# Norms that write split inputs from the turned PSUM banks, and products of the next stage ahead of the last tile's turn

**Profiler page.** One profiled execution on the slowest core, in us unless ns is written; L12 is line 12 of the kernel. 1 busy time (PEld: TensorE's weight loads), 2 busy tenths in 40 slices (PEclk: granted clock), 3 DMA queues, 4 the chain that ended last, 5 costly groups with the idle time before them and its releaser, 6 DMA issues. The chain is left out here.

```text
span 3153.2 us, 36037 instructions
## 1 busy us (share of the span) xinstructions
PE 2830.7 (90%) x13418; PEld 2042.0 (65%) x13419; DVE 1623.9 (52%) x2435; ACT 1087.0 (34%) x1588; POOL 155.0 (5%) x171
## 2 busy tenths in 40 slices
PE   7877889999998899999985878999999999899982
PEld 6655767888777678887774566554656555366541
DVE  4864544444545444445846536751755455266413
ACT  4344543322315433223333231330534333144301
POOL 0530000000000000000003120000000000000002
PEclk9988989999999999999995878999999999999996
DMA  3110223444322222222220035999999899999994
GB/s 129 66 42 28 94 81 140 161 167 178 119 88 94 81 80 80 107 99 77 81 81 0 1 97 214 391 409 408 398 348 374 326 409 360 408 377 346 409 389 154
DMA packets 185235, 621.83 MB, mean 197 GB/s; under 512 B 9619, under 2 KB 15410, under 8 KB 184658
## 3 DMA queue, kind: packets, MB, share of 16 engines
q1 hardware_dynamic: 172176, 573.31, 47.7%
q10 hardware_dynamic: 10530, 37.02, 2.9%
q0 software_dynamic: 2304, 8.39, 0.7%
HBM read 577.54 MB, written 41.16 MB: 196 GB/s over the span
## 5 line engine op out<-in xcount | busy, mean ns | idle before, releaser
L88 DVE TENSOR_TENSOR unit_low<-unit_whole,unit_high 128x4096 fp32r<-128x4096 f32 (+3 forms) x71 | 284.7, 4010 | 157.7 <-ACT unit_high L85 155.1
L85 ACT ACTIVATE unit_high<-unit_whole 128x4096 fp32r<-128x4096 f32 (+2 forms) x65 | 225.7, 3472 | 348.2 <-PE psum L633 283.8
L633 PE MATMUL psum<-high_parts,unit_high 128*128 128x512 f32 x640 | 254.2, 397 | 9.0 <-DVE low_parts L88 9.0
L633 PE MATMUL psum<-low_parts,unit_high 128*128 128x512 f32 x640 | 251.8, 393 | 0.0
L633 PE MATMUL psum<-high_parts,unit_low 128*128 128x512 f32 x640 | 251.7, 393 | 0.0
L85 ACT ACTIVATE moe_w_high<-ring_slot 128x1024 fp32r<-128x1024 f32 x208 | 216.0, 1056 | 67.5 <-PE psum L3636 66.0
L3459 PE MATMUL psum<-ring_slot,hT 128*64 128x512 f32 x1008 | 223.8, 592 | 6.0 <-DMA ring_slot<-in_moe_w_gu 6.0
L633 PE MATMUL psum<-unit_high,hidden_high 128*128 128x512 f32 x512 | 199.6, 390 | 0.0
L633 PE MATMUL psum<-unit_high,hidden_low 128*128 128x512 f32 x512 | 199.3, 389 | 0.0
L633 PE MATMUL psum<-unit_low,hidden_high 128*128 128x512 f32 x512 | 199.2, 389 | 0.0
L3502 DVE TENSOR_SCALAR moe_glu<-psum 128x256 f32<-128x256 f32 x42 | 17.8, 424 | 328.2 <-PE psum L3465 236.4
(11 more groups left out here) (638 smaller groups left out, 5667.3 us busy)
## 6 DMA issues: line engine op xcount, KB each, us to landing
ring_slot<-in_moe_w_gu SPq DMA_DIRECT2D x102, 2048.0 KB, 16.0
unit_whole<-in_moe_w_gu SPq DMA_DIRECT2D x34, 2048.0 KB, 12.1
ring_slot<-in_moe_w_down SPq DMA_DIRECT2D x34, 2048.0 KB, 12.5
ring_last_slot<-in_moe_w_down SPq DMA_DIRECT2D x34, 2048.0 KB, 15.4
unit_whole<-in_w_up SPq DMA_DIRECT2D x16, 2048.0 KB, 7.6
unit_whole<-in_w_down SPq DMA_DIRECT2D x16, 2048.0 KB, 7.5
expert_rows<-zero_row ACTq DMA_DIRECT2D x15, 1536.0 KB, 5.3
unit_whole<-in_w_in SPq DMA_DIRECT2D x5, 2048.0 KB, 7.8
```

The lines of the kernel that those rows point to most:

```text
L85: return act.activation(self.high, self.whole, ACT.Copy)
L88: return dve.tensor_tensor(self.low, self.whole, self.high.bitcast(F32), ALU.subtract)
L633: ins = pe.matmul(bank, a, c, start=(i == 0 and m == 0), stop=(i == len(products) - 1 and m == len(parts) - 1))
```

**Old kernel.**

| what | value |
| --- | --- |
| device time, median of 3 runs | 3159.64 us (3158.92 to 3161.87) |
| span of the profiled execution | 3153.2 us |
| TensorE matmul busy | 2830.7 us, 90% |
| VectorE busy | 1623.9 us, 52% |
| ScalarE busy | 1087.0 us, 34% |
| mean granted TensorE clock | 0.936 |

**Task.**

```python
def rmsnorm(x, g):
    xf = x.astype(jnp.float32)
    y = xf * lax.rsqrt(jnp.mean(xf * xf, axis=-1, keepdims=True) + EPS)
    return (y * g.astype(jnp.float32)).astype(x.dtype)

def mlp(h, w_up, w_down):
    return jnp.square(jax.nn.relu(h @ w_up)) @ w_down

for i in range(DEPTH):
    h = rmsnorm(x, g_mix[i])
    mix = even_mixer(h, ...) if i % 2 == 0 else odd_mixer(h, ...)      # ends in y @ w_out
    x = x + mix
    x = x + cross_attn(rmsnorm(x, g_xattn[i]), rmsnorm(mem, g_mem[i]),
                       wq_x[i], wkv_x[i], gq_x[i], gk_x[i], wo_x[i])
    x = x + mlp(rmsnorm(x, g_mlp[i]), w_up[i], w_down[i])
# then the second block: rms_norm(x, norm_mix_g_2) @ w_in_2, four branches, experts
```

**Patch.** The normed tokens are held as high and low parts at a fixed place. A tile's norm multiplies by the gain before the turn, along the features, with the gain row broadcast by a DMA, and the two parts are written from the turned banks: ScalarE rounds both banks, VectorE subtracts both. At the end of cross output and of the MLP TensorE computes the next stage's first unit for tokens 0 to 255, two banks before and two after the turn of the last tile; the next stage computes columns 256 to 511 of those banks. At the end of the mixer output it computes the two key banks of cross attention. VectorE subtracts the next unit in four quarters between the tiles. The diff, cut to its core:

```diff
@@ Parts, Core @@
+        self.tokens = Parts(None, *(nc.alloc_sbuf_tensor_at(f"tokens_{name}", [P, KT, S], F32R, offset=at)[:, :, :]
+                                    for name, at in (("high", TOKENS_AT), ("low", TOKENS_AT + 4 * KT * S))))
+    def bank(self, n):
+        return self.psum[:, (self.ring_at + n) % MAIN_BANKS, :]
+    def rest_of_quarter(self, dve, u, q):
+        if u < len(self.units):
+            if q == 0:
+                dve.wait_ge(self.unit_rounded.sem, u + 1)
+            n = self.units[u].ktiles // 4
+            ins = self.unit(u)[:, n * q:n * q + n].rest(dve)
+            if q == 3:
+                ins.then_inc(self.unit_split.sem, 1)
@@ new helpers; MAIN_BANKS = 6, EARLY = S // 2 @@
+def main_bank(k, pe, products, width, n, first=0, inputs_split=False):
+    if n >= MAIN_BANKS:
+        pe.wait_ge(k.bank_free.sem, k.bank_free.at(n - MAIN_BANKS + 1))
+    bank = k.bank(n)[0:products[0][0].shape[-1], first:width]
+    for i, (lhsT, rhs) in enumerate(products):
+        if inputs_split:
+            pe.wait_ge(k.input_split.sem, k.input_split.at(i + 1))
+        ins = add_products(pe, bank, lhsT, rhs[:, first:width], i == 0, i == len(products) - 1)
+    ins.then_inc(k.bank_full.sem, 1)
+
+def early_banks(k, pe, u, n):
+    for b, (products, _) in enumerate(feature_banks(k, u, k.tokens[:, :, 0:EARLY])):
+        pe.wait_ge(k.bank_free.sem, k.bank_free.at(n + b - MAIN_BANKS + 1))
+        for i, (lhsT, rhs) in enumerate(products):
+            add_products(pe, k.bank(n + b)[:, 0:EARLY], lhsT, rhs, i == 0, i == KT - 1)
+        yield b
@@ TokenNorm, beside TileNorm (which the stage before the experts keeps) @@
+    def scale(self, dve, t):
+        dve.wait_ge(k.roots.sem, k.roots.at(t + 1))
+        dve.reciprocal(self.rstd[:, t:t + 1], self.rms[:, t:t + 1]).then_inc(k.rstd.sem, 1)
+        dve.wait_ge(k.rstd.sem, k.rstd.at(t + 1))
+        dve.scalar_tensor_tensor(out=self.y[:, t % 2, :], in0=x, scalar=self.rstd[:, t:t + 1], in1=gain,
+                                 op0=ALU.mult, op1=ALU.mult).then_inc(k.normalised.sem, 1)
+    def round(self, act, t):
+        for g in range(2):
+            act.wait_ge(k.turned.sem, k.turned.at(2 * t + g + 1))
+            act.activation(dst.high[:, 4 * g:4 * g + 4, :], self.turned_bank(g), ACT.Copy).then_inc(k.turned_odd.sem, 1)
+    def rest(self, dve, t):
+        for g in range(2):
+            dve.wait_ge(k.turned_odd.sem, k.turned_odd.at(2 * t + g + 1))
+            ins = dve.tensor_tensor(dst.low[:, 4 * g:4 * g + 4, :], self.turned_bank(g),
+                                    dst.high[:, 4 * g:4 * g + 4, :].bitcast(F32), ALU.subtract)
+        ins.then_inc(k.turned_even.sem, 1)
@@ mixer_out_and_norm (was out_and_norm with memory) @@
+                sp.dma_start(mem_gain[:, :], k.ins["g_mem"][i].partition_broadcast(P)).then_inc(k.small_loaded.sem, 16)
...
+                pe.wait_ge(k.unit_split.sem, keys + 1)
+                norm.saved(pe, FIRST - 1)
+                key_bank(0)
+                norm.turn(pe, FIRST + TT - 1)
+                key_bank(1)
...
                     if half == 1:
+                        k.rest_of_quarter(dve, keys, t)
+                        norm.scale(dve, FIRST + t)
                         if t >= 1:
+                            norm.rest(dve, FIRST + t - 1)
@@ cross_out_and_norm (was out_and_norm without memory); the end of mlp is changed in the same way @@
+                for n, (t, half, (products, width)) in enumerate(banks):
+                    main_bank(k, pe, products, width, n)
+                    if half == 1 and t >= 1:
+                        norm.turn(pe, t - 1)
+                pe.wait_ge(k.unit_split.sem, u + 2)
+                norm.saved(pe, 1)
+                for b in early_banks(k, pe, u + 1, len(banks)):
+                    if b == 1:
+                        norm.turn(pe, TT - 1)
...
+                    if half == 0:
+                        k.rest_of_quarter(dve, u + 1, t)
+                        continue
+                    norm.scale(dve, t)
+                    if t >= 1:
+                        norm.rest(dve, t - 1)
@@ mlp, its start; odd_mixer and second_projection are changed in the same way @@
-        inputs = parts_of(k, k.hT, ctx)
...
-                        for b, (products, width) in enumerate(feature_banks(k, u, inputs)):
-                            dense_bank(k, pe, products, width, start[u] + b, BANKS, u == first and b == 0)
+                        for b, (products, width) in enumerate(feature_banks(k, u, k.tokens)):
+                            main_bank(k, pe, products, width, start[u] + b, first=EARLY if u == first else 0)
...
-                for c in range(KT):
-                    inputs[:, c].round(act).then_inc(k.input_rounded.sem, 1)
...
-                for c in range(KT):
-                    dve.wait_ge(k.input_rounded.sem, k.input_rounded.at(c + 1))
-                    inputs[:, c].rest(dve).then_inc(k.input_split.sem, 1)
@@ CrossAttention @@
     def products(self, pe, u):
-        pe.wait_ge(k.unit_split.sem, u + 1)
-        for t, (products, _) in enumerate(token_banks(k, u, self.memory, tiles=MT)):
-            self.project(pe, t, products, 0 if t == 0 else None)
         pe.wait_ge(k.unit_split.sem, u + 2)
         for h, (products, _) in enumerate(feature_banks(k, u + 1, self.tokens)):
-            self.project(pe, MT + h, products, KT if h == 0 else None)
+            self.project(pe, MT + h, products)
     def on_scalar(self, act, u):
-        for c in range(KT):
-            act.activation(self.memory.high[:, c], self.memory.whole[:, c], ACT.Copy, scale=self.gain[:, c:c + 1])\
-               .then_inc(k.input_rounded.sem, 1)
         k.round_unit(act, u + 1)
-        for c in range(KT):
-            self.tokens[:, c].round(act).then_inc(k.input_rounded.sem, 1)
```

More of the change, by code:

```diff
@@ L28 @@
 HALF_K = 4
+MAIN_BANKS = 6
+EARLY = S // 2
+TOKENS_AT = 196544
 class Signal:
@@ L635, in dense_bank, with add_products @@
     ins.then_inc(k.bank_full.sem, 1)
+def add_products(pe, bank, lhsT, rhs, first, last):
+    parts = products_of(lhsT, rhs)
+    for m, (a, c) in enumerate(parts):
+        ins = pe.matmul(bank, a, c, start=(first and m == 0), stop=(last and m == len(parts) - 1))
+    return ins
+def main_bank(k, pe, products, width, n, first=0, inputs_split=False):
[13 more added lines that the diff above has]
+        yield b
 class TileNorm:
@@ L719, in out_and_norm, with memory_parts, token_tiles, mixer_out_and_norm @@
+def memory_parts(k, ctx):
+    return Parts(None, *(k.sb(name, [P, KT, MEM], F32R, ctx=ctx)[:, :, :] for name in ("memory_high", "memory_low")))
+def token_tiles(k, gain):
+    return [(k.x[:, t, :], gain, k.tokens[:, :, t * P:(t + 1) * P]) for t in range(TT)]
+def mixer_out_and_norm(k, i):
+    FIRST = MEM // P
     u = k.consumed
+    keys = u + 2
     with ExitStack() as ctx:
-        ready = isinstance(mixT, Parts)
-        mix = mixT if ready else parts_of(k, mixT, ctx)
-        memory = []
@@ L724, in out_and_norm @@
[L724 to L737, removed]
+        mix = parts_of(k, k.hT, ctx)
+        mem = k.nc.alloc_sbuf_tensor_at(f"mem_{i}", [P, FIRST, D], F32, offset=TOKENS_AT)
+        mem_gain = k.nc.alloc_sbuf_tensor_at(f"mem_gain_{i}", [P, D], F32, offset=TOKENS_AT + 4 * FIRST * D)
@@ new lines, in mixer_out_and_norm @@
+        gain = k.nc.alloc_sbuf_tensor_at(f"mixer_gain_{i}", [P, D], F32, offset=k.hT_at)
+        y = k.sb("tile_y", [P, 2, D], ctx=ctx)
+        norm = TokenNorm(k, y, ctx, [(mem[:, m, :], mem_gain[:, :], k.memory[:, :, m * P:(m + 1) * P]) for m in range(FIRST)]
+                         + token_tiles(k, gain[:, :]))
+        k.room_below_tokens()
+        k.ring_at = 4
+        banks = [(u + half, t, half, token_banks(k, u + half, mix)[t]) for half in range(2) for t in range(TT)]
+        for half in range(2):
+            k.used_at[u + half] = k.bank_full.at(TT * half + TT)
@@ L738, in out_and_norm @@
+        added = [k.bank_free.at(TT + t + 1) for t in range(TT)]
         with k.block() as block:
@@ L740, in _ @@
             def _(sp):
[L741 to L745, removed]
+                sp.dma_start(mem[:, :, :], k.ins["mem"][0].rearrange("(t p) d -> p t d", p=P))\
+                  .then_inc(k.small_loaded.sem, 16)
+                sp.dma_start(mem_gain[:, :], k.ins["g_mem"][i].partition_broadcast(P)).then_inc(k.small_loaded.sem, 16)
@@ L747, in _, with key_bank @@
+                k.load_unit(sp, u + 2)
+                sp.wait_ge(k.input_split.sem, k.input_split.at(KT))
+                sp.dma_start(gain[:, :], k.ins["g_xattn"][i].partition_broadcast(P)).then_inc(k.bias_loaded.sem, 16)
+                k.load_unit(sp, u + 3)
             @block.tensor
             def _(pe):
+                def key_bank(m):
+                    bank = k.psum[:, m, :]
+                    products, _ = token_banks(k, keys, k.memory, tiles=FIRST)[m]
+                    pe.wait_ge(k.bank_free.sem, k.bank_free.at(3 + m))
```

(169 more changed lines are left out.)

140 lines of the change are left out of this document (87 added, 53 removed).

**Predicted.** TensorE was taken to bound the dense stages, losing time where one stage ends and the next begins. The sum was written 3159.6 - 24 - 12 + 8 = 3135.6 us; predicted 3136 us, 3124 to 3150 us in 8 cases of 10.

**Outcome.** Faster: a run takes 1.2% less time than it did.

The changed kernel took 3126.38 us (median of 4 runs, 3121.59 to 3127.31), the kernel before 3160.3 us (median of 4, 3158.92 to 3161.87): 33.9 us less by the medians, ratio 0.9883 with a 95% interval of 0.9866 to 0.99. The forecast was 3136 us with a range from 3124 us. The ratio applied to 3159.64 us gives 3122.7 us, just under that range; the median lies inside it. The interval puts the gain between 31.6 and 42.3 us.

A forecast was written before the change was run, and what follows sets the result against it.

The forecast's parts named there:

- The step that failed is the addition: Sum of the terms over the whole kernel: 3159.6 - 24 - 12 + 8, written as 3135.6 us.
- 24 us for the exits: Two cross output stages, two MLPs: 5.55 us idle and about 1.5 us slow clock saved, less about 1 us; 6 us each.
- 12 us for the quarters: Next unit split in quarters no longer delays first residual adds: 4 us back per cross output stage, 2 us per MLP.
- 8 us for the mixers: Two mixer exits lose 4 us each: no product left to cover the query unit's rounding (3.60 us) and subtraction (4.42 us).
- The meeting of the engines: At each of the four exits, a cost of about 1 us taken off the saving.
- rounding and subtracting the input in eight steps: Second split of the input, before a stage's first product: taken away, within the 6 us per exit; no size of its own.
- two products of 256 columns cost as much as one of 512: Halving costs nothing: 188 matmuls of 256 columns took 21.00 us, 94 of 512 columns the same.
- The strongest way to a slower kernel: Second unit's load lands late, TensorE waits about 8 us at each of four exits, quarters gain nothing: 3176 us; slower 0.04.

**Why the prediction went wrong where it did.**

The main cause of the gain is the half unit of products that TensorE computes while the last token tile of a stage is normed, ahead of that tile's turn (its eight transposes on TensorE). With those products taken out of the changed kernel and nothing else, the time went from 3126.38 to 3156.38 us: 30.0 us of the 33.9 us that had been won. The second cause is the subtraction of the next weight unit in quarters: undone it cost 14.7 us, and put alone into the old kernel it brought 13.4 us. Against both stands a loss at the exits of the two mixer output stages, where moving the key products back behind the meeting of the engines (the point between two stages at which each waits for the others) returned 6.9 us.

Point by point:

- The step that failed is the addition. The forecast took 24 us for the exits and 12 us for the quarters off 3159.6 us, added 8 us for the mixers, and wrote 3135.6 us; these terms give 3131.6 us. The slip of 4 us moved the centre and the range up, when the measured time was lower still. The terms amount to 28 us, and from the first mixer output stage to the start of the second block's attention, which holds all that was changed, the traces show 28.6 us (1320.1 against 1291.5 us). The whole kernel gained more than either, 33.9 us by the medians and at least 31.6 us by the interval, so the right sum would still have been short by some us. The last paragraph says what is known of that rest.
- The four exits (the ends of the two cross output stages and the two MLPs) that now compute a half unit early were put at 6 us each. From the turn of the third tile to the next product that both kernels share they gained 6.2, 6.8, 8.1 and 6.3 us. The first two hold the 1.05 us wait of the MLP's first turn, which belongs to the quarters; without it the four come to 25.3 us against 24. The meeting of the engines had been charged with 1 us; it took 0.41 us.
- That part of this comes from no longer rounding and subtracting the input in eight steps, which the forecast left mixed into the term, is not borne out. Without the early products, but with the new norm and without the eight steps, the four exits take 29.9 us more than in the changed kernel and 2.6 us more than before. The first product of the cross output exits then waits 1.75 us instead of 3.01, but the last turn waits 5.49 us instead of 2.54 behind the new norm; only work in the hole makes that harmless.
- That two products of 256 columns cost as much as one of 512 held nearly: the early products follow each other every 0.120 us where the trace of before had 0.112 us for 256 columns and 0.223 us for 512. Over 192 of them that is about 1.6 us an exit that the sum did not have.
- The quarters were put at 4 us for each cross output stage and 2 us for each MLP, 12 us. In the changed kernel the cross output stages gained 5.0 and 3.6 us; alone in the old kernel they gained 6.3 and 5.9 us. No run separates what makes the difference. Two things in the traces fit it: the new norm's scale with the gain is one instruction on two tensors, 1.28 us where the scale without gain took 0.75 us, and in the first of these stages the next unit's rounding began 2.0 us after the stage's first product instead of 1.3 us. The MLP part was too large: the 1.05 us wait went, and the stretch from first to third turn shortened by 0.1 us.
- The two mixer exits were forecast 4 us worse each, because the query unit's rounding (3.6 us) and subtraction (4.4 us) no longer have products to hide behind. From the start of mixer output to the start of cross output the kernel came out 3.4 and 4.2 us slower, with TensorE idle 8.57 us each time and then at half clock. Computing the keys in the cross attention stage again, with all else of the change kept, removed both waits of 8.57 us and took 3119.49 us, 6.9 us less (4.8 us less in the traces). So the mechanism was right. The exits by themselves, from the turn of the third tile on, came out 3.9 and 3.3 us worse. The rest of the second figure lies ahead of them, in a term that the forecast did not have: 1.6 us of half clock at the start of the second mixer output stage (granted clock 0.86 over its first 12.6 us, 1.00 before). All four kernels with the new norm show it and neither of the two with the old one; its cause is open.
- The strongest way to a slower kernel, the second unit not being ready after half a unit of products, did not happen: all waits of TensorE for a weight unit in the touched part are two of 8.57 us, two of 1.04 us and two of 0.57 us, none of them behind the half unit.

Not settled: by the medians the gain is 33.9 us, 5 us more than the touched part of the traces shows. The spans of the two profiled executions differ by only 27.6 us: that of before (3153.2 us) is a quick one beside its 17 further runs (spans of 3152.8 to 3169.5 us), and that of the changed kernel is the longest of its four. Behind the touched part, where the instructions are the same, the six traces take 1514.0 to 1521.3 us, a variation as large as the missing 5 us. There is a hint that this part became quicker too: the four kernels with the new norm gained 4 to 8 us more at the median than in the touched part of their traces, the old kernel with the quarters alone only 1.6 us more. Nothing was run to test it.

**What to carry to other kernels.**

When the last tile of a stage has to pass through several engines, give TensorE the part of the next stage that needs only the finished tiles; its weights have to be split in time, and it pays as far as it fills the hole. Before moving work ahead of a meeting of the engines, ask what it was hiding behind it: the key products moved here had covered the preparation of the next weights, and moving them left TensorE idle for 8.57 us at each of two places. A long instruction on a helper engine that has slack over a stage can still hold up the first link of a chain; cut it and lay the pieces between the links. And add the terms up twice.

**What the runs showed of the hardware.**

- Folding the gain into the scale changed its price: 128x1024 in fp32 from SBUF took 0.75 us as tensor_scalar and 1.28 us as scalar_tensor_tensor. The Trainium skill, page "VectorE: DVE Perf Modes", section "The perf-mode tier table (the rule you actually need)", has fp32 tensor_scalar from SBUF at twice the rate of tensor_tensor; the two-tensor form here takes about as long as tensor_tensor on as many elements (1.22 us), and the trace agrees in direction (1.28 to 0.75 is a ratio of 1.7).
- Idle stretches of 2.5 and 3.0 us with one turn between them were followed by half clock before the change, and so was one of 5.5 us without the early products; the 0.6 us and 0.4 us left at the same exits were not (granted clock 1.00 over the whole exit). A single idle stretch of 2.6 us ahead of the second mixer output stage was followed by a clock of 1.00 in the kernel before and by 0.86 over 12.6 us in the changed one, so the length of the last idle stretch alone does not tell.
- At the end of the first cross output stage the meeting of all engines cost TensorE 0.41 us where its own work ended last, and 1.75 us, in the kernel without the early products, where VectorE still had to end its last subtraction.
- Executions of the same program vary by more than a profile shows: 17 runs of the kernel before lie between 3154.66 and 3171.35 us, so single traces are better compared stretch by stretch than by their ends.
